# Identity products in TensorE's idle stretches, and in-slot products of the scan issued later, in a two-layer decoder kernel

**Profiler page.** How to read it: one execution, slowest core, us unless ns; L and a number is a source line. 1 busy time by engine, 2 the same in 40 slices (tenths; PEclk the granted TensorE clock), 3 DMA queues, 4 the chain that set the end, 5 groups by cost and what they waited for, 6 DMA issues and landing times.

```text
span 2456.7 us, 32749 instructions
## 1 busy us (share of the span) xinstructions
PE 2323.5 (95%) x10950; PEld 1912.6 (78%) x10950; DVE 1452.3 (59%) x1918; ACT 1030.9 (42%) x1127; POOL 220.3 (9%) x327
## 2 busy tenths in 40 slices
PE   8999898999999999999947599989999999999996
PEld 6888687888888888888835588778888888888885
DVE  5545757566667775567737655465445444444455
ACT  4443534444444334443333154344544433344432
POOL 0000058401111111001300000000000000000000
PEclk9999999999999999999968799999999999999998
DMA  7555164768787667757784165555555555555553
GB/s 238 184 185 163 63 226 138 247 226 267 255 256 260 229 221 239 234 198 250 234 198 150 52 202 188 174 189 193 190 189 188 192 190 192 193 188 188 189 192 116
DMA packets 135856, 483.02 MB, mean 197 GB/s; under 512 B 16496, under 2 KB 18032, under 8 KB 134608
## 3 DMA queue, kind: packets, MB, share of 16 engines
q1 hardware_dynamic: 120432, 429.44, 53.5%
q0 software_dynamic: 14048, 50.80, 6.6%
q10 hardware_dynamic: 1280, 1.48, 0.2%
HBM read 457.80 MB, written 19.14 MB: 194 GB/s over the span
## 4 chain that ended last, share of the span: by engine, by line
PE 90%; DVE 5%; DMA 2%; issue 1%; ACT 1%; DVEq 0%; SPq 0%; ACTq 0%
PE ps L352 28%; PE ps L354 28%; PE ps L353 28%; PE ps L368 1%; PE ps L650 1%; PE ps L611 1%; DVE w_lo L994 1%; DMA h_quarter<-res 1%; DMA raw<-in_w_in 1%; DVE gated L1571 1%; DVE gated L1569 1%; DMA raw<-in_w_glu 1%; DVE res L1224 0%; ACT w_hi L711 0%; PE ps L625 0%
## 5 line engine op out<-in xcount | busy, mean ns | idle before, releaser
L994 DVE TENSOR_TENSOR w_lo<-raw,w_hi 128x1024 fp32r<-128x1024 f32 x775 | 950.4, 1229 | 850.1 <-ACT w_hi L711 847.3
L711 ACT ACTIVATE w_hi<-raw 128x1024 fp32r<-128x1024 f32 x775 | 820.4, 1060 | 1173.7 <-PE ps L354 1135.3
L352 PE MATMUL ps<-w_hi,x_hi 128*128 128x512 f32 x2304 | 905.7, 393 | 18.5 <-DVE x_lo L1002 15.1
L354 PE MATMUL ps<-w_hi,x_lo 128*128 128x512 f32 x2304 | 899.4, 390 | 0.0
L353 PE MATMUL ps<-w_lo,x_hi 128*128 128x512 f32 x2304 | 899.0, 390 | 0.0
L352 PEld LDWEIGHTS ps<-w_hi,x_hi 128*128 128x128 f32 x2304 | 434.2, 188 | 109.3 <-DVE x_lo L1002 17.0
L354 PEld LDWEIGHTS ps<-w_hi,x_lo 128*128 128x128 f32 x2304 | 433.9, 188 | 91.4
L353 PEld LDWEIGHTS ps<-w_lo,x_hi 128*128 128x128 f32 x2304 | 434.3, 189 | 88.7
L352 PE MATMUL ps<-w_hi,hid_hi 128*128 128x512 f32 x704 | 275.2, 391 | 0.0
L353 PE MATMUL ps<-w_lo,hid_hi 128*128 128x512 f32 x704 | 274.1, 389 | 0.0
L354 PE MATMUL ps<-w_hi,hid_lo 128*128 128x512 f32 x704 | 274.0, 389 | 0.0
(11 more groups left out here) (210 smaller groups left out, 1350.4 us busy)
## 6 DMA issues: line engine op xcount, KB each, us to landing
raw<-in_w_inA SPq DMA_DIRECT2D x192, 512.0 KB, 4.3
raw<-in_w_inB SPq DMA_DIRECT2D x160, 512.0 KB, 4.3
raw<-in_w_outA SPq DMA_DIRECT2D x96, 512.0 KB, 4.3
raw<-in_w_outB SPq DMA_DIRECT2D x80, 512.0 KB, 4.2
raw<-in_w_in SPq DMA_DIRECT2D x64, 512.0 KB, 4.1
raw<-in_w_gate SPq DMA_DIRECT2D x64, 512.0 KB, 4.3
raw<-in_w_glu SPq DMA_DIRECT2D x64, 512.0 KB, 4.3
raw<-in_w_out SPq DMA_DIRECT2D x32, 512.0 KB, 4.2
```

The costliest lines, as they stand in the source:

```text
L352: pe.matmul(o, hi[:, kt + k, cols], WH[:, s, k, 0:width], start=(kt + k == 0), stop=False)
L354: last = pe.matmul(o, lo[:, kt + k, cols], WH[:, s, k, 0:width], start=False, stop=(kt + k == depth - 1))
L711: act.activation(WH[:, s, :, 0:width], RAW[:, s, :, 0:width], ACT.Copy).then_inc(hi_ready, 1)
L994: dve.tensor_tensor(WL[:, s, :, 0:width], RAW[:, s, :, 0:width], WH[:, s, :, 0:width].bitcast(F32), ALU.subtract).then_inc(lo_ready, 1)
```

**Timings so far.**

| | before |
|---|---|
| time, median of 3 | 2462.67 us (2458.52 to 2462.84) |
| the profiled execution's own time | 2458.5 us |
| its span | 2456.7 us |
| TensorE (PE) busy | 2323.5 us, 95% |
| VectorE (DVE) busy | 1452.3 us, 59% |
| ScalarE (ACT) busy | 1030.9 us, 42% |
| mean granted TensorE clock | 0.976 of full |
| the chain that ended last | PE 90%, DVE 5%, DMA 2% |

**Reference program.**

```python
for i in range(DEPTH):
    j = i // 2
    if i % 2 == 0:
        mix = _hybrid_attention(h, positions, attn_w_in[j], ...)
    else:
        mix = _s5_glu(h, s5_a_re[j], s5_a_im[j], ...)
    h = _layernorm(DEEPNORM_ALPHA * h + mix, ln1_g[i], ln1_b[i])
    ple = (p[i] @ ple_w[i]) * jax.nn.sigmoid(h @ ple_gate_w[i])
    h = _layernorm(DEEPNORM_ALPHA * h + _swiglu(h, ffn_w_in[i], ffn_w_out[i]) + ple, ln2_g[i], ln2_b[i])
# _s5_glu: bu = u B_bar; states by s_t = A_bar s_(t-1) + bu_t over the sequence; y = states C + d * h; z = gelu(y)
```

**Change tried.** A helper `fill` issues products of the identity tile with itself into PSUM tiles that hold nothing needed at that point. It is called at the very start (6), after the first two transposes of the input (10), in six slots of attention (3 each), and in the gate phase of each layer behind the first transposes (18). The 64 in-slot products of the scan get a further wait: they start once the scan's low half has done 46 of its 62 steps.

```diff
             pe.wait_ge(ident_in, 16)
+            def fill(out, count):
+                for _ in range(count):
+                    pe.matmul(out, ID[:], ID[:], start=True, stop=True)
+            fill(Y[:, 1, 0:P], 6)
...
             turn_x(0)
             turn_x(1)
+            fill(Y[:, 1, 0:P], 10)
...
                 if s >= 3:
                     values(s - 3)
+                if 4 <= s < HEADS + 2:
+                    fill(TP[:, 0, 0, 0:P], 3)
                 if 1 <= s <= 2 * HEADS:
                     turn_probs(s - 1)
...
                                 turn(g0 + j + 1, RES[:], 256 * (j + 1))
+                            if j == 0:
+                                fill(Y[:, 1, 0:P], 18)
                             pe.wait_ge(turned, g0 + j + 1)
...
             pe.wait_ge(kk_in, 16 * 16)
+            pe.wait_ge(scan[0], 3 * 46)
```

**Forecast.** TensorE, busy 95% of the span, was taken to set the end through its chain. Terms -2.3 -1.0 -1.3 +1.8 summed to -2.8 us, or 2459.9 us from the median; predicted 2459.5 us, range 2454.5 to 2464.5.

**After the run.** Change in run time: -0.2%.

| | before | after |
|---|---|---|
| time, median of 12 runs each | 2460.8 us (2458.52 to 2463.22) | 2456.65 us (2453.28 to 2458.64) |
| ratio, 95% interval | | 0.998 (0.9971 to 0.9989) |
| profiled execution: its own time, span | 2458.5, 2456.7 us | 2455.14, 2453.3 us |
| TensorE busy | 2323.5 us | 2335.4 us |
| mean granted clock | 0.976 | 0.978 |

The change makes the kernel faster by 0.2%, about 4 us. TensorE is busy 12 us more and yet the end comes earlier.

What follows compares the result with a forecast made beforehand.

Steps and rivals of the forecast that it cites:

- The two gains in the gate phases: First products behind the filled waits run at 2.4 GHz: restarts give back 2.3 us in layer 1, 1.5 in layer 0.
- overshoot in layer 0: Layer 0's gate phase: 18 fillers outlast the 3.8 us wait by 0.5 us, leaving 1.0 us saved there.
- attention: Six attention slots: clock already full, three fillers take 0.7 us per slot against shorter idle times, costing about 1.8 us.
- the scan: Later in-slot products take some 17.4 us and still fit; the read-out starts at full clock, about 1.3 us saved.
- the start: Kernel's beginning: the first chunk would run faster, but the third waits for weights from DMA, so nothing is gained.

**Why the prediction held, and which of its terms did not.**

The kernel went from 2460.8 to 2456.65 us (medians of 12 runs each), ratio 0.998 with an interval of 0.9971 to 0.9989. The prediction said 2459.5 us within 2454.5 to 2464.5, so the range held the time and the direction was right. Its terms add up to a gain of 2.8 us, where about 4 came. The two gains in the gate phases were right and carry the result. The overshoot in layer 0, attention, the scan and the start were not, and it is partly luck that the sum is near: attention and the overshoot were priced 1.2 and 0.5 us too high, the scan's gain 0.8 too high, and the start's loss of 2.0 us was put at nothing. The three runs of before that the forecast started from, with a median of 2462.67 us, also stood 1.9 us above the later median of twelve; from that median the same sum gives 2458.0.

**The gate phases: right, and the main cause.** The prediction said that fillers in the waits of 3.8 and 5.08 us hold the 2.4 GHz level, and that this gives back 1.5 us in layer 0 and 2.3 us in layer 1. This is the main cause of the measured gain: behind the filled waits TensorE runs at full clock where it ran at half before, 4.0 us in all. The first 24 products of the gate phase took 9.15 us in layer 0 and 10.01 in layer 1 before, and 7.60 and 7.61 us after: 1.55 and 2.40 us won. In the four traces of kernels with 18 fillers these stretches took 7.59 to 7.61 us; in the four without, or with six only, 9.15 to 9.19 and 9.69 to 10.19. No trace stands between. With the gate fillers taken out of the change, the kernel took 2458.98 us against 2456.65 with them; with the gate fillers alone it took 2457.94, against 2460.73 for before beside it. Those times alone do not prove it, as both ratios have intervals that touch 1. The traces do, and the mean granted clock of all executions agrees with them: 0.9768 with the gate fillers alone against 0.9753 for before beside it, 0.9782 for the full change against 0.9764 without its gate fillers, and with six fillers a place 0.9755, as before. With six fillers a place, 1.5 us of products, 2.44 and 3.73 us of the waits stayed idle, the granted clock fell to the 1.2 GHz level again, the products stepped by 0.43 us, and the kernel took 2459.35 us, not clear of before.

That clock is a gate with two positions in these traces: stretches read 0.50 or 1.00, and a value between is a window that holds both. The Trainium skill, "TensorE: Matmul & The Clock Gate", section "What's actually happening", says that the throttled state is the default and that activity releases it. By that rule the trace agrees: products that compute nothing of use keep it released. The same page, section "Wait — 56ns, not 53.3ns?", gives a start-to-start step for 512 columns of 426.7 ns cold and 215.7 ns warm; the trace has 0.43 us, and 0.23 us where the weights are reloaded for each product, a little more than the page's figure.

**The overshoot in layer 0: wrong by 0.5 us, to the good.** The fillers were to outlast the wait of 3.8 us and cost 0.5. They cost nothing: from the transposes to the first product it took 4.84 us with the 18 fillers (399.36 to 404.20) and 4.87 us without (396.99 to 401.86). The 18 took 0.22 us each from start to start (400.24 to 404.20), not 0.24: 3.96 us in all. And by starts the room behind the transposes was 3.99 us (4.87 less the 0.88 of the transposes), where the wait that the timeline lists, 3.80, counts from a modelled end.

**Attention: the term was mis-sized, 1.8 us said, 0.4 to 0.6 in the traces.** The prediction compared three fillers of 0.7 us with the idle times that the timeline shows (0.28 us in the typical slot) and took the rest as cost. From the last product before attention to the first behind it took 50.15 us before, 50.52 to 50.71 in the three traces with these fillers. The idle time in the timeline counts from the modelled end of a record, while the next product can start well before that end. In the typical slot of before, the start of the last value product and the start of the transposes behind it were 0.65 us apart with the wait (274.35 to 275.00) and 0.22 without one: the room was 0.43 us, not 0.28. In the trace of before, with the wait and without:

```profile
274.35 0.38 PE L488 MATMUL ps<-probs_t,v_dil 128*128 128x128 f32 x2
275.00 0.55 PE L478 MATMUL ps<-ident,probs 128*128 128x128 f32 x3 [0.28 <-DVE probs L1169]
...
281.48 0.38 PE L488 MATMUL ps<-probs_t,v_dil 128*128 128x128 f32 x2
281.70 0.49 PE L478 MATMUL ps<-ident,probs 128*128 128x128 f32 x3
```

The period of such a slot went from 3.57 to 3.74 us, 0.17 more, where 0.42 was forecast.

The prediction also said that the clock is already full in attention. It was in the one trace of before. In two of the five traces without attention fillers it fell there, and the stretch took 51.04 and 51.90 us. In two of the three traces with them it fell too, at about 258 us, in slots ahead of those that have them. A fall that began where the fillers stand, or would stand, is in one trace only, of the gate fillers alone at about 270 us. So the fillers may pay for themselves over many executions; with three traces against five this is not shown.

**The scan: the mechanism does not work reliably.** The prediction let the 64 in-slot products, now held back until the scan's low half has done 46 steps, start slowly, last 17.4 us and end just before the scan's low half, so that the read-out, the products that turn the states into outputs, begins at full clock and 1.3 us are won. They took 15.36 us. The 15.48 us from which the full-speed cost was derived already held a slow stretch; with no slow stretch, in two other traces, they took 13.8, which is 0.22 us each and not 0.24. So the products ended 3.8 us before the low half, and in that wait the clock could fall. From the first read-out product to the next phase took 38.35 us before and 37.88 after, 0.5 us won. In the five traces with the move it was 36.82, 36.82, 36.84, 37.88 and 38.79 us: the whole 1.5 us in three, little or nothing in two, at waits of 3.37 to 3.83 us behind the products. The limit that the prediction set on this gain is there: where the clock held, the second half of the read-out began 14.6 us behind the first, just after the scan's high half ended, against 16.3 before (15.1 was said). In the timing of the move alone nothing is to be measured (2459.98 us, ratio 0.9999, 0.999 to 1.0008), nor in its mean clock (0.9751, 0.9752 for before beside it). The move on top of the gate fillers came out 2.3 us below the gate fillers alone (2455.68 and 2457.94, timed side by side). The runs do not settle which of the two is typical.

**The start: said to be neutral, it cost 1.6 us in both traces that have it.** Here 6 and 10 identity products stand ahead of the first chunk of weights. The prediction saw that this chunk would run faster and that the third waits for its weights, and took it that nothing is gained or lost. It missed what that longer wait does. TensorE arrived early, waited 2.06 us in place of 0.87, and the clock fell in the third chunk, which took 4.76 us in place of 3.20. It did so in both traces that have the start fillers, behind waits of 2.06 and 2.04 us, and in none of the six without, with waits of 0.21 to 1.31. The other 0.4 of the 2.0 us lost at the start is that the third chunk began later (21.78 us against 21.36), which lies within the 21.36 to 22.19 of the traces without start fillers. With the start fillers taken out, the kernel took 2455.0 us against 2456.65 for the full change, in line with that, though not timed side by side. Another time speaks against it: start fillers, attention fillers and the scan's move together took 2458.98 us, 1.8 below before (ratio 0.9993, 0.9984 to 1.0002) and 1.0 below the scan's move alone, where by the sizes read in the traces they would be about 1 us slower than before. So what the start costs on average stays open.

**What no term covered.** Of the 3.4 us between the two spans, 1.3 lie between the last product of layer 0 and the first of the scan's part, 41.6 us before and 40.3 after. Nothing of the change acts there: TensorE waits for the norm and for the transfers of the quarters of the state. Over the eight traces this stretch took 40.3 to 44.8 us, whatever the kernel. That is variation between executions, and large enough to hide any single part of this change in one of them. So the trace's own 3.4 us is the sum of 4.2 won in the gates (of which 0.2 lie ahead of layer 0's first product, and are there without the gate fillers too), 1.3 in that stretch and 0.5 in the scan, less 2.0 at the start and 0.6 in attention.

**What to carry to other kernels.**

A wait that ends in dense products costs twice when the clock falls in it: once for the wait, and once for the slow products behind it. In this kernel products without use, sized to fill nearly the whole wait and placed so that they end just before the data come, took the second part away (4.0 us in two places) and cost nothing to be seen. A third of them won nothing. Where the next wait is for a DMA, running faster only made that wait longer, and in both traces of it the clock fell there. Effects of this size are judged from the same stretch in several traces, since single times move by more than the effect.

**What the runs showed of the hardware that was not expected.**

The clock fell behind rather short idle times: in the third chunk after 2.06 us, in the gate phase with six fillers after 2.44 us. Yet it held through waits of 3.46, 3.46 and 3.60 us behind the in-slot products in three executions and fell at 3.37 and 3.83 us in two. So the length of the idle time alone did not decide it. Which stretches fell differed from trace to trace. In attention, with waits of 2.0 us and less, the clock was full throughout in the traces of before, of the six fillers, of the gates with the scan and of the change without its start fillers. It read 0.57 to 0.63 over windows of 4 to 8 us in those of the gate fillers alone and of the scan's move alone, and 0.72 from 256 to 262 us in those of the full change and of the change without its gate fillers.

At the very start the window view says 1.00 while the trace of before has products in steps of 0.43 us (12.47 to 15.46 us). There the steps of the products are the better witness.
